# Two attention steps in one slot of the projection stage of a hybrid decoder block

**Profile.** One profiled execution on the slowest core, in us unless ns is written; L12 is line 12 of the kernel. 1 busy time (PEld: TensorE's weight loads), 2 busy tenths in 40 slices (PEclk: granted clock), 3 DMA queues, 4 the chain that ended last, 5 costly groups with the idle time before them and its releaser, 6 DMA issues.

```text
span 2698.3 us, 47880 instructions; the slowest of 8 cores (2692.0 to 2698.3 us)
## 1 busy us (share of the span) xinstructions
PE 2635.3 (98%) x17632; PEld 1632.6 (61%) x17632; DVE 1528.0 (57%) x1931; ACT 749.8 (28%) x1760; POOL 558.8 (21%) x610
## 2 busy tenths in 40 slices
PE   6999999999999999999999999999999999999997
PEld 4666665664665566466756667566556646655653
DVE  1478457873454355355675773778535534543558
ACT  3655202330221122022256551143102202201212
POOL 2454200330100110010174451024111000001004
PEclk9999999999999999999999999999999999999999
DMA  9654643544543643464886657264354345335443
GB/s 165 122 87 70 132 118 63 83 92 71 99 69 55 108 73 57 79 95 75 138 219 106 92 80 179 48 109 74 85 101 78 59 75 94 69 65 95 89 76 125
DMA packets 100644, 254.17 MB, mean 94 GB/s; under 512 B 42178, under 2 KB 46402, under 8 KB 95426
## 3 DMA queue, kind: packets, MB, share of 16 engines
q0 software_dynamic: 50832, 199.95, 44.5%
q1 hardware_dynamic: 49588, 51.17, 6.6%
HBM read 425.85 MB, written 16.78 MB: 164 GB/s over the span
## 4 chain that ended last, share of the span: by engine, by line
PE 82%; issue 6%; DVE 6%; DMA 2%; ACT 2%; POOL 1%; DVEq 0%; SPq 0%; ACTq 0%; POOLq 0%
PE ps L519 45%; PE ps L690 14%; PE ps L527 11%; PE ps L656 5%; PE ps L680 5%; ACT arena L705 1%; DMA arena<-arena 1%; DVE arena L1107 1%; DVE arena L996 1%; DVE arena L1062 1%; DMA arena<-sinks 1%; DVE arena L956 1%; DMA arena<-x 1%; ACT arena L716 1%; DVE arena L911 0%
## 5 line engine op out<-in xcount | busy, mean ns | idle before, releaser
L519 PE MATMUL ps<-arena 128*128 128x342 bf16 x8448 | 1231.0, 308 | 5.2 <-ACT arena L765 3.2
L519 PEld LDWEIGHTS ps<-arena 128*128 128x128 bf16 x8448 | 816.3, 97 | 418.6 <-issue 7.2
L775 ACT ACTIVATE arena<-ps 128x342 f32<-128x342 f32 x528 | 236.5, 454 | 1171.9 <-PE ps L519 1171.6
L527 PE MATMUL ps<-arena 128*128 128x384 bf16 (+4 forms) x3168 | 481.2, 311 | 24.8 <-DMA arena<-x 21.0
L690 PE MATMUL ps<-arena 128*128 128x512 bf16 (+1 forms) x2288 | 467.4, 367 | 3.6 <-DVE arena L1107 3.6
L527 PEld LDWEIGHTS ps<-arena 128*128 128x128 bf16 x3168 | 304.0, 98 | 185.1 <-issue 44.3
L1079 DVE TENSOR_SCALAR arena<-arena 128x1024 f32<-128x1024 f32 x176 | 132.2, 751 | 459.9 <-ACT arena L775 457.4
L690 PEld LDWEIGHTS ps<-arena 128*128 128x128 bf16 x2288 | 223.5, 98 | 246.2 <-issue 7.0
L1135 POOL DMA_DIRECT2D arena<-w_up x176 | 112.9, 647 | 929.9 <-PE ps L519 572.1
L1107 DVE TENSOR_TENSOR arena<-arena,ps 128x512 f32<-128x512 f32 (+1 forms) x208 | 130.0, 641 | 219.8 <-PE ps L690 162.6
L656 PE MATMUL ps<-arena 128*128 128x256 bf16 (+3 forms) x1632 | 239.4, 308 | 0.7 <-ACT arena L765 0.5
(11 more groups left out here) (85 smaller groups left out, 1450.9 us busy)
## 6 DMA issues: line engine op xcount, KB each, us to landing
arena<-w_up POOLq DMA_DIRECT2D x176, 512.0 KB, 7.5
arena<-w_down POOLq DMA_DIRECT2D x64, 704.0 KB, 8.0
arena<-w_in POOLq DMA_DIRECT2D x68, 512.0 KB, 7.6
arena<-w_out POOLq DMA_DIRECT2D x16, 1024.0 KB, 10.5
out<-arena SPq DMA_DIRECT2D x15, 1024.0 KB, 4.0
arena<-xtm SPq DMA_DIRECT2D x6, 2048.0 KB, 35.1
arena<-ln SPq DMA_DIRECT2D x8, 1024.0 KB, 10.4
arena<-x POOLq DMA_DIRECT2D x16, 384.0 KB, 23.7
```

Source lines behind the costliest of these rows:

```text
L519: ins = pe.matmul(ps[:, b, 0:n], w[:, kc, :], src[:, kc, t0:t0 + n], start=(kc == 0), stop=(kc == KC - 1))
L527: ins = pe.matmul(ps[:, b, 0:n], w[:, kc, :], columns(u, kc, t0, n), start=(kc == 0), stop=(kc == KC - 1))
L775: act.activation(out=ubuf[:, 2 * (ch % 2) + h, t0:t0 + n], in_=ps[:, b, 0:n], func=AF.Copy).then_inc(free[b], 1)
```

**Old kernel.**

| | before |
|---|---|
| time, median of 3 runs | 2725.35 us (2700.56 to 3057.35) |
| time of the profiled execution | 2700.18 us |
| span of its slowest core | 2698.3 us |
| TensorE matmuls busy | 2635.3 us (98%) |
| VectorE busy | 1528.0 us (57%) |
| ScalarE busy | 749.8 us (28%) |
| GpSimd busy | 558.8 us (21%) |
| TensorE's share of the chain that ended last | 82% |

**Task.**

```python
proj = jnp.einsum("bsd,de->bse", x, w_in[l])
q, k, v, gate_b, gate_c, h = jnp.split(proj, split_pts, axis=-1)
# rope on q and k; 16 query heads, 2 key heads of 64
attn = sliding_window_gqa(q, k, v, attn_sinks[l])      # window 128, a sink per head
conv = gate_b * causal_depthwise_conv(gate_c * h, short_conv_w[l])
mix = jnp.concatenate([attn, conv], axis=-1)
x = layer_norm(DEEPNORM_ALPHA * x + jnp.einsum("bsm,md->bsd", mix, w_out[l]), ln1_g[l], ln1_b[l])
u = causal_depthwise_conv(jnp.einsum("bsd,df->bsf", x, ffn_w_up[l]), ffn_conv_w[l])
a, g = jnp.split(u, 2, axis=-1)
y = jnp.einsum("bsf,fd->bsd", jax.nn.silu(a) * g, ffn_w_down[l])
x = layer_norm(DEEPNORM_ALPHA * x + y, ln2_g[l], ln2_b[l])
```

**Modification.** Steps go in pairs. A slot has the scores of steps 2a and 2a+1 and the products of steps 2a-4 and 2a-3. Behind each slot come three further events, "step", "rest" and "turn", and all four kinds are spread evenly over the projection groups. VectorE merges step 2a in the slot and step 2a+1 in "step", takes the denominators in "step" and "rest", and splits the two steps of the pair before in "turn", the event just ahead of the next slot. Events other than slots fall at the end of a group, unless a slot in the middle of one takes them along. The scores have four banks, the projections three (and the few transposes on TensorE share those), and the products of both steps lie in the two halves of one bank. The transposed probabilities have four buffers instead of three.

```diff
-CONV = (0, 1, 2, 3)
+CONV = (0, 1, 2)
-SB, PTB, OB = ((4,), (5,)), (6,), (7,)
+SB, OB = (((3,), (4,)), ((5,), (6,))), (7,)
...
-            nslots = len(STEPS[u]) + 4
-            order, s, due = [], 0, []
-
-            def slot():
-                order.append(("slot", s, 0))
-                if due:
+            nslots = len(STEPS[u]) // 2 + 2
+            order, e, due = [], 0, []
+            events = [(kind, s) for s in range(nslots) for kind in ("slot", "step", "rest", "turn")][:-3]
+
+            def event():
+                order.append(events[e] + (0,))
+                if due and events[e][0] in ("slot", "rest"):
                     order.append(due.pop(0))
...
-                if s < nslots and s * whole <= done * (nslots - 1):
+                if any(events[k][0] == "slot" and k * whole <= done * (len(events) - 1) for k in range(e, len(events))):
                     order.append(("half", item, 0))
-                    while s < nslots and s * whole <= done * (nslots - 1):
-                        slot()
-                        s += 1
+                    while e < len(events) and e * whole <= done * (len(events) - 1):
+                        event()
+                        e += 1
...
-                bs = [begin((u, "S", s, kv), SB[kv]) for kv in range(2)]
+                bs = [begin((u, "S", s, kv), SB[s % 2][kv]) for kv in range(2)]
...
-                b = begin((u, "O", s), OB)
+                b, half = begin((u, "O", s // 2), OB) if s % 2 == 0 else banks.of((u, "O", s // 2))[0], s % 2 * 256
...
                     elif kind == "slot":
-                        if 0 <= a - 3 < ns and queries(STEPS[u][a - 3][1])[1] == 2:
-                            turned(u, a - 3)
-                        if a < ns:
-                            if a == 0:
+                        for s in (2 * a, 2 * a + 1) if 2 * a < ns else ():
+                            if s == 0:
                                 taken(pe, (u, "v", len(VG[u]) - 1))
...
+                            scores(u, s)
+                        for s in (2 * a - 4, 2 * a - 3) if a >= 2 else ():
+                            weighted(u, s)
+                    elif kind == "turn":
+                        for s in (2 * a - 2, 2 * a - 1) if 0 < a and 2 * a - 2 < ns else ():
+                            if queries(STEPS[u][s][1])[1] == 2:
+                                turned(u, s)
...
-                    if kind == "slot":
-                        if a < ns:
-                            exps(u, a)
-                        if 0 <= a - 4 < ns:
-                            attn_out(u, a - 4)
-                    elif kind == "C":
+                    if kind == "slot" and 2 * a < ns:
+                        exps(u, 2 * a)
+                    elif kind == "step" and 2 * a < ns:
+                        exps(u, 2 * a + 1)
+                    if kind in ("slot", "rest") and a >= 2 and kind == ("rest" if 2 * a - 2 < ns else "slot"):
+                        attn_out(u, 2 * a - 4)
+                        attn_out(u, 2 * a - 3)
+                    if kind == "C":
...
+                if s >= 2:
+                    dve.wait_ge(prob_ready.s, prob_ready.at((u, s - 2)))
                 dve.wait_ge(expd.s, expd.at((u, s)))
...
-                    dve.wait_ge(probT_in[s % 3].s, probT_in[s % 3].at((u, s)))
-                    pT = probT[s % 3]
+                    dve.wait_ge(probT_in[s % 4].s, probT_in[s % 4].at((u, s)))
+                    pT = probT[s % 4]
                 if s >= 2:
-                    landed(dve, (u, "O", s - 2))
+                    landed(dve, (u, "O", s // 2 - 1))
...
                     if kind == "slot":
-                        if a < ns:
-                            merged(u, a)
-                        if 0 <= a - 1 < ns:
-                            probabilities(u, a - 1)
-                        if 0 <= a - 3 < ns:
-                            split(u, a - 3)
+                        if 2 * a < ns:
+                            merged(u, 2 * a)
+                    elif kind == "step":
+                        if 2 * a < ns:
+                            merged(u, 2 * a + 1)
+                            probabilities(u, 2 * a)
+                    elif kind == "rest":
+                        if 2 * a < ns:
+                            probabilities(u, 2 * a + 1)
+                    elif kind == "turn":
+                        if 0 < a and 2 * a - 2 < ns:
+                            split(u, 2 * a - 2)
+                            split(u, 2 * a - 1)
```

More of the change, by code:

```diff
@@ L193, in _build @@
         prob = [za.get(BF16, [512]) for _ in range(4)]
-        probT = [za.get(BF16, [4, 128]) for _ in range(3)]
+        probT = [za.get(BF16, [4, 128]) for _ in range(4)]
         pdp = [za.get(BF16, [2, 512]) for _ in range(2)]
@@ L267, in _build @@
         divided = signal("divided")
-        probT_in = [signal("probT_in%d" % i, 16) for i in range(3)]
+        probT_in = [signal("probT_in%d" % i, 16) for i in range(4)]
         ln_step = signal("ln_step")
@@ L359, in conv_order @@
                     due += [("tap", item[1], 1), ("tap", item[1], 0)]
[L360 to L365, removed]
+                while e < len(events) and e * whole <= done * (len(events) - 1):
+                    event()
+                    e += 1
+            assert e == len(events) and not due, (e, due)
             return order
@@ L548, in turned @@
                 nq = queries(i)[1]
-                b = begin((u, "PT", s), PTB)
+                b = begin((u, "PT", s), CONV)
                 pe.wait_ge(prob_ready.s, prob_ready.at((u, s)))
@@ L566, in weighted @@
                     prev = vc[:, p0:p0 + 64] if u and i == 2 else v[:, i - 1, p0:p0 + 64]
-                    pe.matmul(ps[p0:p0 + 64, b, 0:2 * nq], v[:, i, p0:p0 + 64], pdp[s % 2][:, 0, 2 * nq * kv:2 * nq * (kv + 1)],
+                    pe.matmul(ps[p0:p0 + 64, b, half:half + 2 * nq], v[:, i, p0:p0 + 64], pdp[s % 2][:, 0, 2 * nq * kv:2 * nq * (kv + 1)],
                               start=True, stop=False)
-                    ins = pe.matmul(ps[p0:p0 + 64, b, 0:2 * nq], prev, pdp[s % 2][:, 1, 2 * nq * kv:2 * nq * (kv + 1)],
+                    ins = pe.matmul(ps[p0:p0 + 64, b, half:half + 2 * nq], prev, pdp[s % 2][:, 1, 2 * nq * kv:2 * nq * (kv + 1)],
                                     start=False, stop=True)
-                ins.then_inc(full[b], 1)
+                if s % 2:
+                    ins.then_inc(full[b], 1)
             def row_turned(u, r):
@@ L627, in _ @@
                     elif kind == "slot":
-                        if 0 <= a - 3 < ns and queries(STEPS[u][a - 3][1])[1] == 2:
-                            turned(u, a - 3)
-                        if a < ns:
-                            if a == 0:
+                        for s in (2 * a, 2 * a + 1) if 2 * a < ns else ():
+                            if s == 0:
                                 taken(pe, (u, "v", len(VG[u]) - 1))
-                            if STEPS[u][a][1] == STEPS[u][0][1]:
-                                pe.wait_ge(rot.s, rot.at((u, "q", 2 * STEPS[u][a][0] + 1, len(QT[u]) - 1)))
-                            scores(u, a)
-                        if 0 <= a - 4 < ns:
-                            weighted(u, a - 4)
-                    elif kind != "tap":
+                            if STEPS[u][s][1] == STEPS[u][0][1]:
+                                pe.wait_ge(rot.s, rot.at((u, "q", 2 * STEPS[u][s][0] + 1, len(QT[u]) - 1)))
+                            scores(u, s)
[5 more added lines that the diff above has]
+                                turned(u, s)
+                    elif kind in ("C", "H", "B"):
                         t0, n = (BT if kind == "B" else CT)[u][t]
@@ L648, in _ @@
                             for p in range(4):
-                                taken(pe, (u, "O", STEPS[u].index((p, i))))
+                                taken(pe, (u, "O", STEPS[u].index((p, i)) // 2))
                             for t, (t0, nt) in enumerate(BT[u]):
@@ L725, in attn_out @@
                 q0, nq = queries(i)
-                b = landed(act, (u, "O", s))
-                act.activation(out=mixT[:, 2 * p:2 * p + 2, q0:q0 + nq], in_=ps[:, b, 0:2 * nq].rearrange("p (a b) -> p a b", a=2),
-                               func=AF.Copy).then_inc(free[b], 1)
+                b, half = landed(act, (u, "O", s // 2)), s % 2 * 256
+                ins = act.activation(out=mixT[:, 2 * p:2 * p + 2, q0:q0 + nq],
+                                     in_=ps[:, b, half:half + 2 * nq].rearrange("p (a b) -> p a b", a=2), func=AF.Copy)
+                if s % 2:
+                    ins.then_inc(free[b], 1)
             def root(u, key, r):
@@ L1206, in _ @@
                     if kind == "slot":
[L1207 to L1210, removed]
+                        if 2 * a < ns:
+                            sink_shift(u, 2 * a)
+                    elif kind == "step":
+                        if 2 * a < ns:
```

(9 more changed lines are left out.)

**Forecast.** The prediction took TensorE, which hardly stops in the changed stage, as the limit. From 2700 us it took off 14 us (merged slots, bank waits) and added 27 us (handover): about 2713 us, range 2684 to 2742 us.

**Effect.** The kernel now needs 1.4% more time.

| | before | after |
|---|---|---|
| time, median of six executions | 2700.84 us | 2742.62 us |
| ratio, 95% interval | | 1.0145 [1.0111, 1.0178] |
| span of the profiled execution | 2698.3 us | 2739.0 us |
| TensorE matmuls busy | 2635.3 us (98%) | 2641.1 us (96%) |
| mean granted clock of that core | 0.995 | 0.990 |

The account below looks back on a forecast made before the run.

Parts of the forecast that it names:

- The gain of merged slots: TensorE's slots: half of 68 go, each saving about 0.22 us lost at changes of tile form, about 8 us in all.
- The waits for banks: TensorE's waits for a bank in the two stages, some 6 us, can go as four score banks now alternate.
- Three projection banks: Projections on TensorE: having three banks adds little, since a bank has about 5 us to come free.
- The handover: VectorE's splits to TensorE's products: TensorE waits 0.5 to 1.9 us or nothing, mean 0.8 us, 34 times, 27 us.
- strongest way to the other side: VectorE has no real backlog, reaches the splits a group ahead; handover under 10 us in all, time about 2692 us.

**Why the prediction named the place and missed the size.**

The main cause of the 42 us is the handover from VectorE's splits to TensorE's products: TensorE can multiply a pair of steps only when VectorE has made the masked operands of both. The change put these splits into the event just ahead of the slot that multiplies them (an event is a place in the order that all engines walk, about one projection group long). There GpSimd's tap sums (its part of the convolution), 2.0 to 2.5 us each, lie over some of them and stretch them, so that TensorE waits. In the trace after it waited 40.6 us for the splits, against 3.8 us before. With the splits moved one event earlier the kernel took 2695.66 us, with the products moved one event later 2706.48 us; with the tap sums cut to 8 columns, the others left out, and the distance left as it was, 2699.03 and 2701.77 us.

The prediction said 2713 us, from 2700 by a gain of 14 and a loss of 27 us, and a range up to 2742 us. Point by point:

- **The gain of merged slots** was put at 8 us, from tile forms changed half as often. It came: an unhindered pair takes 1.11 us where two single slots took 1.34 us. That the changes of tile form are the reason was not tested by itself.
- **The waits for banks** were to go, some 6 us in the two stages. They did go, but the scores had waited only 3.9 us over the whole span, all of it in the first stage. With these waits gone and the splits one event earlier the kernel was at 0.9972 of the time before, which is 7.6 us and not 14: the waits for the splits were 4.9 us, against 3.8 us before, and products waited 2.4 us for ScalarE to clear the bank that two steps now share.
- **Three projection banks** were said to add little. The kernel before with three banks instead of four took 2701.70 us, ratio 0.9999, and in the profile after projections waited 0.8 us for a bank to be read out.
- **The handover** was named as the main cost, and was. Its size was wrong: a mean of 0.8 us for 34 slots, 27 us. It measured 40.6 / 34 = 1.2 us. The step that failed is the one that took four operations of 793 ns, 3.2 us, for the splits of every pair, and from it a wait of 0.5 to 1.9 us where there was one. The mean was not too short: the 128 splits of the profile after took 92.7 us, 2.9 us for four. But it hides the spread. The four took 1.42 us where GpSimd stood aside and up to 4.42 us under its tap sum, and a short turn gives nothing back, as TensorE does not wait less than nothing. The measured waits run from none, in 11 of the 34 slots, to 3.2 us: 2.5 us each at the 11 pairs whose splits lay under a tap sum, 0.6 us at the others. Cutting the sums short took 26 us off the waits.
- **The clock** had no term in the sum. After many of the long waits the granted clock fell to 0.50 for some 3 us, as in the stretch from 218 to 222 us behind waits of 0.78 and 2.06 us. Over the span it was 0.990 instead of 0.995, about 14 us. In the runs where the waits were 4.9 us (splits one event earlier) and 14.5 us (short tap sums) the clocks of all cores were 0.993 to 0.996, as before.

With both terms as measured the sum comes out: 37 us more of handover waits, 14 us of clock, less 8 us of merged slots and 4 us of score waits, is 39 us; the spans differ by 40.7 us.

The prediction's strongest way to the other side was that VectorE reaches the splits early enough, for about 2692 us. It did not happen in the changed order. Moving the splits one event earlier made it so, and gave 2695.66 us.

**What to carry to other kernels.**

When a change shortens the distance between a producer and its consumer, read the producer's duration as minimum, median and maximum and see what runs beside it; its mean over a stage where it had slack does not give the wait. Here a mean of 0.8 us a split stood for 0.41 us alone and up to 3.0 us beside GpSimd. Where TensorE is the limit, look at the clock behind waits of some 2 us as well: here 37 us more of waits brought 14 us of lost clock with them. A change that regroups work may be right and its handover one event short: look at both before giving it up.

**What the runs showed of the hardware.**

- VectorE's 128x512 bf16 product of two SBUF operands took 0.41 us alone and up to 3.0 us while GpSimd added two SBUF tensors of 128x1024 f32 (2.52 us beside the four that took 4.42 us). With the GpSimd sums 8 columns wide the longest took 1.27 us, about the length of GpSimd's normalising (1.17 us) beside it. The Trainium skill, "SBUF — State Buffer", section "SBUF: two separate sides", says that the port pair shared by the two engines is "an **exclusive lock**, not a bandwidth split", and counts a VectorE operation with two SBUF inputs among those that contend with a GpSimd operation that reads SBUF. The trace agrees: 3.0 us is about one sum and the split itself, and each of the 84 splits with no GpSimd operation of the two kinds beside it took 410 to 427 ns.
- TensorE's granted clock was 1.00 until 218 us, 0.50 from 219 to 221 us after two stops of 0.78 and 2.06 us, and 1.00 again from 222 us under steady matmuls. The Trainium skill, "TensorE: Matmul & The Clock Gate", section "What's actually happening", describes the lower clock as the default that activity lifts; by that the trace agrees. A stop of 2 to 3 us does not always cost clock: behind one of 3.03 us, until 182.37 us, it stayed at 1.00, and the 26 waits of the kernel with short tap sums, 14.5 us in all and the longest 2.6 us, cost none that can be seen (0.995). What tells the two cases apart was not tested.
- With the tap work hung behind an earlier event of the order, GpSimd's sums still fell beside VectorE's splits, in 12 of 34 turns instead of 11. In the turn looked at, the sum started when ScalarE had delivered, at 1558.64 us, beside splits that began at 1558.00 us.
